# Probabilities times values: three passes on split fp32r operands replaced by one plain fp32 product

### Which function is being tuned?

```python
def reference(x, ...):
    x = x + 0.5 * swiglu(rmsnorm(x, ffn1_norm), ffn1_w_gate, ffn1_w_up, ffn1_w_down)
    x = x + sink_window_attention(rmsnorm(x, mix_norm), ...)
    x = x + 0.5 * swiglu(rmsnorm(x, ffn2_norm), ffn2_w_gate, ffn2_w_up, ffn2_w_down)
    return rmsnorm(x, final_norm)

def sink_window_attention(h, w_qkv, b_qkv, sinks, w_o, b_o):
    qkv = h @ w_qkv + b_qkv
    q, k, v = jnp.split(qkv, [Q_DIM, Q_DIM + KV_DIM], axis=-1)
    ...
    scores = jnp.einsum('bcqkgd,bcskd->bckgqs', q, kb).astype(jnp.float32) * scale
    ...
    probs = jax.nn.softmax(jnp.concatenate([scores, sink], axis=-1), axis=-1)[..., :-1]
    o = jnp.einsum('bckgqs,bcskd->bcqkgd', probs.astype(v.dtype), vb)
    return o.reshape(bsz, seq, Q_DIM) @ w_o + b_o
```

### What was edited?

The product takes the turned probabilities and the values as plain fp32, one matmul for each pair of chunk and head in place of three. ScalarE copies the probabilities out of PSUM and the values beside the zeros; the two remainders on VectorE are gone. The turned probabilities have two buffers in place of one, and the values with their zeros lie where a row of biases lay before, so that the zeros wait for the additions that read it.

```diff
-    probs_T_hi = at("probs_T_hi", 188, [P, 2, 4 * P], F32R)
-    v_split = at("v_split", 200, [P, 2, 2, 3, DH], F32R)
-    probs_T_lo = at("probs_T_lo", 204, [P, 2, 4 * P], F32R)
+    probs_T = at("probs_T", 200, [P, 2, 2, 4 * P])
+    v_pad = at("v_pad", 188, [P, 2, 3, DH])
...
-            pool.memset(v_split[:, :, :, 1, :].bitcast(F32), 0.0).then_inc(v_gap_zeroed, 1)
+            pool.wait_ge(b_o_added, TT)
+            pool.memset(v_pad[:, :, 1, :], 0.0).then_inc(v_gap_zeroed, 1)
...
             def times_v(u):
 
-                pe.wait_ge(v_split_done, u + 1)
+                pe.wait_ge(v_padded, u + 1)
+                if u == 0:
+                    pe.wait_ge(v_gap_zeroed, 1)
                 for cc in range(2):
                     cols = slice(cc * 256, (cc + 1) * 256)
                     for s in range(2):
-                        pe.wait_ge(probs_T_ready, 2 * u + s + 1)
-                        mm = three_passes(banks[2][:, cols],
-                                          [((v_split[:, 0, cc, s:s + 2, :].rearrange("p h d -> p (h d)"),
-                                             v_split[:, 1, cc, s:s + 2, :].rearrange("p h d -> p (h d)")),
-                                            (probs_T_hi[:, s, cols], probs_T_lo[:, s, cols]))], s == 0, s == 1)
+                        if cc == 0:
+                            pe.wait_ge(probs_T_ready, 2 * u + s + 1)
+                        mm = pe.matmul(banks[2][:, cols], v_pad[:, cc, s:s + 2, :].rearrange("p h d -> p (h d)"),
+                                       probs_T[:, u % 2, s, cols], start=s == 0, stop=s == 1, skip_group_check=True)
                 mm.then_inc(pv_done, 1)
...
                     act.wait_ge(probs_turned, b + 1)
-                    if u >= 1:
-                        act.wait_ge(pv_done, u)
-                    else:
-                        act.wait_ge(b_o_added, TT)
-                    act.activation(probs_T_hi[:, s, :], banks[2 + s][:, :], ACT.Copy).then_inc(probs_T_hi_done, 1)
+                    if u >= 2:
+                        act.wait_ge(pv_done, u - 1)
+                    act.activation(probs_T[:, u % 2, s, :], banks[2 + s][:, :], ACT.Copy).then_inc(probs_T_ready, 1)
 
-            def v_hi(u):
+            def pad_v(u):
...
-                act.activation(v_split[:, 0, :, 0:3:2, :],
+                act.activation(v_pad[:, :, 0:3:2, :],
                                v_at[:, 2 * t:2 * t + 2, i * P:(i + 1) * P].rearrange("p c (s d) -> p c s d", s=2), ACT.Copy
-                               ).then_inc(v_hi_done, 1)
+                               ).then_inc(v_padded, 1)
...
-            def v_lo(u):
...
-            def take_probs(u):
-                for s in range(2):
-                    dve.wait_ge(probs_T_hi_done, 2 * u + s + 1)
-                    dve.tensor_tensor(probs_T_lo[:, s, :], banks[2 + s][:, :], probs_T_hi[:, s, :].bitcast(F32),
-                                      ALU.subtract).then_inc(probs_T_ready, 1)
```

More of the change, by code:

```diff
@@ L320, in trunk @@
         v_gap_zeroed = sem("v_gap_zeroed")
+        v_padded = sem("v_padded")
         scores_done = sem("scores_done")
@@ L327, in trunk @@
         probs_turned = sem("probs_turned")
-        probs_T_hi_done = sem("probs_T_hi_done")
         probs_T_ready = sem("probs_T_ready")
-        v_hi_done = sem("v_hi_done")
-        v_split_done = sem("v_split_done")
         pv_done = sem("pv_done")
@@ L977, in plain_hi @@
                     if q and b < 2:
-                        act.wait_ge(v_split_done, 16)
+                        act.wait_ge(pv_done, 16)
                     elif q and b == 2:
@@ L1254, in v_hi @@
                     act.wait_ge(v_zeroed, 1)
-                    act.wait_ge(turned, TT)
+                    act.wait_ge(b_o_added, TT)
                 else:
                     act.wait_ge(pv_done, u)
-                act.activation(v_split[:, 0, :, 0:3:2, :],
+                act.activation(v_pad[:, :, 0:3:2, :],
                                v_at[:, 2 * t:2 * t + 2, i * P:(i + 1) * P].rearrange("p c (s d) -> p c s d", s=2), ACT.Copy
-                               ).then_inc(v_hi_done, 1)
+                               ).then_inc(v_padded, 1)
             def take_outputs(u):
@@ L1287, in _ @@
                     take_outputs(u - 2)
-                if u >= 1:
-                    v_hi(u - 1)
+                if u >= 2:
+                    pad_v(u - 1)
                 exps(u)
+                if u == 1:
+                    pad_v(0)
                 if u >= 1:
@@ L1310, in _ @@
             take_outputs(14)
-            v_hi(15)
+            pad_v(15)
             for t in range(4):
@@ L1898, in _ @@
                 maxima(u)
-                if u >= 1:
-                    v_lo(u - 1)
                 if u % 4 == 0:
@@ L1904, in _ @@
                 inverses(u)
-                if u >= 1:
-                    take_probs(u - 1)
                 for n in SPLIT_AHEAD[u]:
@@ L1923, in _ @@
             take_output(14)
-            v_lo(15)
             add_o(1, 0)
@@ L1927, in _ @@
             rstd(N_FFN2, 4)
-            take_probs(15)
             lo_wo(10)
```

### What does the profiler show before the change?

The page is one execution under the profiler, slowest core; times in us unless marked ns, Lnnn a source line. Parts: engine busy times, 40 slices in busy tenths (PEclk is TensorE's granted clock), DMA queues, the critical chain, the costliest instruction groups (busy, mean ns, idle before and its releaser), DMA issues.

```text
span 1591.6 us, 21761 instructions
## 1 busy us (share of the span) xinstructions
PE 1570.0 (99%) x7432; PEld 1309.3 (82%) x7432; DVE 1053.5 (66%) x1811; ACT 687.9 (43%) x1422; POOL 58.8 (4%) x52
## 2 busy tenths in 40 slices
PE   6999999999999999999999999999999999999998
PEld 5888888888888888888888888888888888888886
DVE  7965556656469755863688778765555655497666
ACT  7433333333244444633566655433333333344454
POOL 0000000000000000051222100000000000000000
PEclk9999999999999999999999999999999999999999
DMA  5333222222386333543312522332333332864343
GB/s 176 112 133 122 103 99 99 99 99 99 141 325 201 107 99 98 129 93 80 67 54 67 164 88 80 119 113 99 102 114 115 113 108 74 297 244 139 93 133 119
DMA packets 157734, 195.59 MB, mean 123 GB/s; under 512 B 43616, under 2 KB 96992, under 8 KB 157664
## 3 DMA queue, kind: packets, MB, share of 16 engines
q1 hardware_dynamic: 157520, 194.42, 37.2%
q10 hardware_dynamic: 144, 0.26, 0.0%
HBM read 145.89 MB, written 48.76 MB: 122 GB/s over the span
## 4 chain that ended last, share of the span: by engine, by line
PE 94%; DVE 3%; DMA 1%; ACT 1%; issue 1%; SPq 0%; DVEq 0%
PE bank L618 91%; DMA stage_u<-in_ffn_w_up 1%; PE bank L853 1%; PE bank L839 1%; PE bank L648 1%; DVE raw L1527 0%; PE bank L767 0%; DVE hn L1411 0%; DVE buf L1544 0%; DVE slot L1536 0%; ACT forms L960 0%; DVE slot L1475 0%; DVE forms L1448 0%; ACT x_res L966 0%; DVE w L1383 0%
## 5 line engine op out<-in xcount | busy, mean ns | idle before, releaser
L618 PE MATMUL bank<-forms,slot 128*128 128x512 f32 x3744 | 851.9, 389 | 0.9 <-DVE buf L1555 0.6
L618 PEld LDWEIGHTS bank<-forms,slot 128*128 128x128 f32 x3744 | 702.0, 188 | 147.3 <-DVE slot L1536 1.4
L618 PE MATMUL bank<-b_ring,a_ring 128*128 128x512 f32 x1848 | 420.6, 389 | 0.0
L618 PEld LDWEIGHTS bank<-b_ring,a_ring 128*128 128x128 f32 x1848 | 346.5, 188 | 72.1 <-DVE b_ring L1579 0.4
L1023 ACT ACTIVATE buf<-bank 128x512 f32<-128x512 f32 x120 | 71.5, 598 | 334.3 <-PE bank L618 333.1
L1544 DVE TENSOR_TENSOR buf<-buf,bank 128x512 f32<-128x512 f32 x120 | 82.1, 685 | 182.5 <-PE bank L618 94.4
L1041 ACT ACTIVATE a_ring<-a_raw 128x512 fp32r<-128x512 f32 x154 | 97.1, 630 | 210.7 <-DMA a_raw<-hidden_forms 210.6
L1576 DVE TENSOR_TENSOR a_ring<-a_raw,a_ring 128x512 fp32r<-128x512 f32 x154 | 106.0, 688 | 108.8 <-ACT a_ring L1041 108.4
L618 PE MATMUL bank<-w,hT 128*128 128x512 f32 (+1 forms) x576 | 116.4, 358 | 0.0
L618 PE MATMUL bank<-hT,w 128*128 128x512 f32 x480 | 113.6, 393 | 0.0
L618 PEld LDWEIGHTS bank<-w,hT 128*128 128x128 f32 x576 | 93.7, 189 | 14.6 <-DVE x_res L1612 0.3
(11 more groups left out here) (126 smaller groups left out, 1175.2 us busy)
## 6 DMA issues: line engine op xcount, KB each, us to landing
a_raw<-hidden_forms SPq DMA_DIRECT2D x154, 256.0 KB, 2.6
hidden_forms<-buf SPq DMA_DIRECT2D x148, 256.0 KB, 2.1
stage_g<-in_ffn_w_gate SPq DMA_DIRECT2D x22, 1024.0 KB, 5.3
stage_u<-in_ffn_w_up SPq DMA_DIRECT2D x22, 1024.0 KB, 7.7
down_w<-in_ffn_w_down SPq DMA_DIRECT2D x16, 1024.0 KB, 9.1
x_res<-in_x SPq DMA_DIRECT2D x16, 512.0 KB, 8.5
stage_qkv<-in_attn_w_qkv SPq DMA_DIRECT2D x32, 256.0 KB, 3.7
stage_o<-in_attn_w_o SPq DMA_DIRECT2D x64, 128.0 KB, 2.9
```

The lines of the kernel that those rows point to most:

```text
L618: mm = pe.matmul(psum, lhs, rhs, start=(first and n == 0 and v == 0), stop=(last and n == len(parts) - 1 and v == 2), skip_group_check=True)
```

### How fast was the old version?

| | us |
|---|---|
| median of three runs | 1593.03 |
| profiled execution | 1593.56 |
| its span | 1591.6 |
| TensorE busy with matmuls | 1570.0 (99%) |
| TensorE weight loads (beside the matmuls) | 1309.3 (82%) |
| VectorE busy | 1053.5 (66%) |
| ScalarE busy | 687.9 (43%) |
| GpSimd busy | 58.8 (4%) |

### What was expected?

The prediction took TensorE's own time to bound the attention stage. Over 16 steps it added 5.0 to 6.6 us for plain fp32 and took off at most 0.2 us for VectorE, forecasting 1598.4 us, range 1596.4 to 1600.2 us.

### Faster or slower?

Change in run time: +0.25%.

The changed kernel takes 1597.40 us (median of ten runs, 1597.05 to 1597.77) against 1593.48 us for ten runs of the kernel before beside it: a ratio of 1.0025, with a 95% interval from 1.0017 to 1.0033. The change makes the kernel slower by 3.9 us. The profiled execution's span grows from 1591.6 to 1595.6 us.

The account below looks back on a forecast made before the run.

Parts of the forecast that it names:

- The sum: Over 16 attention steps: 5.0 to 6.6 us more TensorE time, less at most 0.2 us from VectorE; forecast 1598.4 us.
- TensorE's own time bounds the attention: Attention stage, 640 to 960 us: the only wait charged to TensorE is 0.2 us, for a VectorE evacuation.
- the price read from the score products: Score products, already plain fp32: 32 records take 1.99 us; one lasts about 124 ns for 128 columns if tiles run together.
- The doubling: Score products on TensorE: 120 issued, 240 records in the trace, so one plain fp32 product is executed as two.
- the overlap: Score records on two alternating half-array tiles run side by side, each about 124 ns for 128 columns.
- The strongest way to the other side: Score records not overlapped, 62 ns each: eight 256-column records take about 1.0 us, kernel near 1586.5 us; chance of faster 0.05.
- The added TensorE time: Plain products in attention: 1.74 to 1.84 us a step against 1.43, so 5.0 to 6.6 us more over 16 steps.
- The lower end: Record of 256 columns in the new product: 218 ns, with a whole-array fp32 transpose at 109 ns for 128 columns.
- The upper end: Record of 256 columns in the new product: 230 ns.
- The relief of VectorE: Per step, two probability remainders (1.17 us on the chain in one step) and one of the values go; worth at most 0.2 us.
- the wait that the prediction named: TensorE waiting for a VectorE evacuation between 640 and 960 us: 0.2 us, the only wait charged to it there.

### Why was the prediction right?

The prediction was 1598.4 us, within 1596.4 to 1600.2, and slower with a chance of 0.88; the kernel took 1597.40 us. The mechanism was right. The sum was somewhat too high: it added 5.0 to 6.6 us of TensorE time and took off at most 0.2 us, which from 1593.03 us gives 1597.8 to 1599.6 us. The measured time lies just below that, inside the stated range by the margin that was added to the sum.

**What bounds the stage.** The prediction said that TensorE's own time bounds the attention, so that a longer product goes to the end in full. That held almost in full. The stretch that holds the 16 attention steps, from the last projections before them to the first turning of the second feed-forward block, took 226.37 us before and 230.41 us after the change. With every plain product made twice in the changed kernel it grew by another 27.61 us, against 16 x 1.73 = 27.7 us of added products. Of the change itself about 0.3 us did not reach the end: a wait took it up (below).

**The main cause.** The slowdown is TensorE's price for plain fp32. Four products of 256 columns are executed as eight records that start 215 to 216 ns apart, 1.73 us a step; the twelve fp32r passes that they replace start about 120 ns apart and take 1.43 to 1.45 us. With nothing but the passes put back, in the changed kernel, the stretch became 4.45 us shorter and the kernel took 1592.65 us, the time of the kernel before within the interval (0.9989 to 1.0008). With nothing but the products exchanged, in the kernel before, the stretch became 4.41 us longer and the kernel took 1597.35 us against 1592.97 us. So the exchange of the products, made in either direction, moves the stretch by 4.4 us. Read from the starts of TensorE's records where no wait disturbs them, the price itself is a little higher: the nine steps whose product is followed by a projection grew by 0.28 us, the seven whose product is followed by scores by 0.31 us, 4.7 us in all.

Two records of 216 ns for 256 columns are 432 ns for one product, where three passes take about 360. The granted clock is 1.00 in the stretch, which is the 2.4 GHz level, and at it 432 ns are about four cycles a column. The Trainium skill (FP8 and Floating Point Precision, TensorE Precision Notes) says that true fp32 takes four passes through the array; the trace agrees, with two records of about two cycles a column each.

**The step that carried the forecast: the price read from the score products.** The scores, the products of queries and keys, were plain fp32 already, on half of the array's rows, the two heads in turn. The prediction counted twice as many records as products, and took the score records' 62 ns each for two half-array tiles working side by side, 124 ns in truth. The doubling held (128 records for 64 products). So did the overlap: records of the two heads start in pairs 6 to 7 ns apart, and with the products of one head issued together its records come 112 ns apart where they are alone, the kernel took 1603.33 us, 5.9 us more, and the stretch grew by 6.5 us. The Trainium skill (TensorEngine Tiling (Array Packing), Key Properties) states that different tiles can run matmuls in parallel; these starts agree with it. The strongest way to the other side, that a half-array record costs 62 ns by itself, a little over one cycle a column, and that a whole-array record would do as well, is refuted by the 112 ns and by the 216 ns.

**What was mis-sized.** Two terms, both small and both to the same side. The added TensorE time was forecast as 5.0 to 6.6 us; it measured 4.7 us, of which 4.4 us reached the end. The forecast took 218 to 230 ns for a record of 256 columns. The lower end is the fp32 transposes, which start 109 ns apart for 128 columns, scaled to 256; the 216 ns measured are close to it. The upper end stands without a working: twice the score records' 124 ns would be 248. Those 124 ns were too many, since a pair of score records starts every 112 ns in the middle of a piece of 32; the rest lies at the ends of the piece, where the second pair starts 213 ns after the first and the next product 202 ns after the last record.

The relief of VectorE was forecast at 0.2 us at most, from the list of TensorE's waits, and measured 0.37 to 0.41 us: the stretch of the changed kernel with the three passes put back is 0.41 us shorter than that of the kernel before, and the kernel before with the plain product alone has one 0.37 us longer than the changed kernel. Most of it lies in the first step. In the kernel before, the piece of the chain that holds this step's product is

```profile
761.48 4.51 PE bank L618 x24
```

and it shrinks to 4.20 us with the three passes kept and the remainders gone. The list of waits did not have it because the stall stands before a weight load, as "issue" (time for which the profile shows no cause); in the kernel before the first records of that product read:

```profile
764.11 0.19 PEld L618 LDWEIGHTS bank<-probs_T_hi,v_split 128*128 128x128 f32 x1 [0.29 <-issue]
764.14 0.35 PE L618 MATMUL bank<-probs_T_hi,v_split 128*128 128x256 f32 x1
```

Another wait, before the turning of step 8's probabilities, also shows as a stall before a weight load. It ends with VectorE's evacuation of step 7's output; the list of TensorE's waits had 0.2 us of it, and it is the wait that the prediction named. In the kernel before:

```profile
838.23 0.86 PEld L853 LDWEIGHTS bank<-ident,probs 128*128 128x128 f32 x8 [0.61 <-issue]
```

In the changed kernel with the three passes put back:

```profile
837.15 0.86 PEld L851 LDWEIGHTS bank<-ident,probs 128*128 128x128 f32 x8 [0.54 <-issue]
```

In the kernel before with the plain product alone:

```profile
839.48 0.85 PEld L853 LDWEIGHTS bank<-ident,probs 128*128 128x128 f32 x8 [0.33 <-issue]
```

In the changed kernel:

```profile
839.96 0.86 PEld L851 LDWEIGHTS bank<-ident,probs 128*128 128x128 f32 x8 [0.23 <-issue]
```

It hardly depends on the remainders: without them it is 0.54 us in place of 0.61, though 1.17 us of remainders stood on the chain ahead of it. The plain product alone shortens it from 0.61 to 0.33 us, as TensorE comes there later; with every product made twice no stall is listed there at all. This wait took up the 0.3 us of added TensorE time that did not reach the end.

**Where VectorE's saving went.** VectorE's busy time fell by 22.6 us, ScalarE's stayed (687.9 and 687.5 us). Of this the end saw the 0.4 us above; the rest lay beside TensorE's work. The terms add up: 4.7 us of TensorE time, less 0.3 us of the wait in the first step and 0.4 us of the wait before the turning of step 8 (0.61 to 0.23), are 4.0 us, the growth of the span from 1591.6 to 1595.6 us; the timed runs say 3.9 us.

### What carries over to other kernels?

Where TensorE is busy without a gap, count its cycles for a change of number format before counting what it frees elsewhere: here one plain fp32 product took 432 ns where three fp32r passes took 360, and 22.6 us less work on VectorE gave back 0.4 us. Price a new form from starts in a trace that already holds it, and check two things first: how many records one instruction leaves, and whether neighbours run side by side on parts of the array. For waits in front of a matmul, look at the weight loads too, and compare the same stretch in both chains. A wait off TensorE's own work can take up part of a longer product, so an exchange that is undone need not show its whole price: here 4.4 of 4.7 us.

### What did the runs show that was not expected?

The order in which half-array products are issued is worth some 6 us in this kernel, with the same instructions: the time went from 1597.40 to 1603.33 us (one run), the attention stretch grew by 6.5 us; and pairs form even across the end of one head's products and the start of the other's, so that a rough count of "side by side or not" missed by half.
